# Second feed-forward in seven block products a pair of tiles, with the down product in three rounds

### What is the reference?

```python
D_MODEL, SEQ, D_FF, DEPTH = 1024, 512, 2816, 2

def swiglu(h, wg, wu, wd):
    return (jax.nn.silu(h @ wg) * (h @ wu)) @ wd

def reference(x, ...):
    for layer in range(DEPTH):
        h = rms_norm(x, ffn_norm[layer, 0])
        x = x + 0.5 * swiglu(h, ffn_w_gate[layer, 0], ffn_w_up[layer, 0], ffn_w_down[layer, 0])
        h = rms_norm(x, mix_norm[layer])
        x = x + (hybrid_mixer(h, ...) if layer % 2 == 0 else pool_mixer(h, ...))
        h = rms_norm(x, ffn_norm[layer, 1])
        x = x + 0.5 * swiglu(h, ffn_w_gate[layer, 1], ffn_w_up[layer, 1], ffn_w_down[layer, 1])
    return x
```

### What does the change do?

In the second feed-forward, the first pair of tiles stays as it was. Each of the ten others becomes a step: gate and up weights of two tiles are cut into 2 x 2 quarters (rows in halves, columns in halves), and x into quarters (feature halves by token halves). Seven products of combined quarters (Strassen, in Winograd's form) replace eight; a product is two banks' halves, 24 matmuls of 256 columns. GpSimd makes the four sums of weights a step, the sums of x once, and the low part of the seventh product. ScalarE copies three partial results out of PSUM and VectorE adds to them. Weights land as groups of 2 MB in two buffers, and `w_hi` and `w_lo` have three slots. The down product is run in three rounds, of 8, 8 and 6 blocks, after steps 3, 7 and 10, each adding to x.

```diff
+ROUNDS = (((0, 8), (1, 2, 3)), ((8, 8), (4, 5, 6, 7)), ((16, 6), (8, 9, 10)))
+STEPS = KF // 2 - 1
+FORMS = 7
+H = T // 2
+WP = KD * P
+CONV = (1,)
...
+W_AT = [n % 2 * KH2 * P for n in range(U_END)]
+W_FREE = [n - 1 for n in range(U_END)]
...
+            W_AT[U_FFN[ffn] + j] = j % 3 * WP
+            W_FREE[U_FFN[ffn] + j] = U_FFN[ffn] + j - (2 if j > 1 else 1)
...
 # TensorE
+            def form(ffn, s, m):
+                q, n = q_of(ffn, s), u_form(ffn, s, m)
+                bank = ps_s[:, (s + 1) % 2 + 2 * (m in (1, 3, 5)), :]
+                if m < 2 and s < 3:
+                    pe.wait_ge(up_scaled if m else gate_scaled, TILES_BEFORE[ffn] + s)
+                elif m == 0:
+                    pe.wait_ge(last_scaled, q - 1)
+                elif m == 1:
+                    pe.wait_ge(added, 3 * q - 3)
+                elif m == 2:
+                    pe.wait_ge(snapped, 3 * q + 1)
+                elif m == 3:
+                    pe.wait_ge(added, 3 * q + 1)
+                elif m == 4:
+                    pe.wait_ge(snapped, 3 * q + 2)
+                elif m == 5:
+                    pe.wait_ge(snapped, 3 * q + 3)
+                elif m == 6:
+                    pe.wait_ge(added, 3 * q + 2)
+                pe.wait_ge(lo_ready, n + 1)
+                for j in range(2):
+                    for k in range(4):
...
+                        last_mm = three(bank[:, j * H:(j + 1) * H], weight(w_hi, n, at, at + P), weight(w_lo, n, at, at + P),
+                                        x_hi, x_lo, m in (0, 1, 3) and j == 0 and k == 0, j == 1 and k == 3,
+                                        skip_group_check=True)
+                last_mm.then_inc(unit_done, 1)
+            def down_round(ffn, version_out, r):
...
+                pe.wait_ge(turn_lo_ready, q_of(ffn, last_step))
+                for d in range(2):
...
+                    blocks(d, range(many - 2))
+                pe.wait_ge(turn_lo_ready, q_of(ffn, last_step) + 1)
+                for d in range(2):
+                    blocks(d, range(many - 2, many)).then_inc(unit_done, 1)
...
 # ScalarE
+            def step(ffn, s):
+                q, n = q_of(ffn, s), u_form(ffn, s, 0)
+                follows = s not in [steps_[0] for _, steps_ in ROUNDS]
+                split(n + 2)
+                if follows:
+                    pair_of_silu(q - 1)
+                if s == 1:
+                    act.wait_ge(xt_lo_ready, 2 * CONV.index(ffn) + 2)
+                else:
+                    act.wait_ge(pair_product, q)
+                snapshot(ffn, s, 0, pair_gu[:, :, 0, H:T])
+                split(n + 3)
+                if follows:
+                    pair_high(ffn, s - 1)
+                split(n + 4)
+                snapshot(ffn, s, 2, pair_gu[:, :, 0, 0:H])
+                split(n + 5)
+                snapshot(ffn, s, 3, pair_gu[:, :, 1, 0:H])
+                split(n + 6)
+                split(n + 7)
+                split(n + 8)
 # VectorE
+            def step(ffn, s):
+                q, n = q_of(ffn, s), u_form(ffn, s, 0)
+                follows = s not in [steps_[0] for _, steps_ in ROUNDS]
+                if follows:
+                    scale_last(ffn, s - 1)
+                split(n + 2)
+                if follows:
+                    product(q - 1)
+                split(n + 3)
+                add_to(ffn, s, 1, pair_gu[:, :, 0, H:T])
+                split(n + 4)
+                if follows:
+                    pair_low(ffn, s - 1)
+                dve.wait_ge(added, 3 * q + 1)
+                c11 = pair_gu[:, :, 0, H:T]
+                tt(c11, c11, rstd_of(H, 2), ALU.mult).then_inc(pair_scaled, 1)
+                split(n + 5)
+                add_to(ffn, s, 4, pair_gu[:, :, 1, 0:H])
+                dve.wait_ge(lo_ready, n + 7)
+                split(n + 7)
+                add_to(ffn, s, 5, pair_gu[:, :, 0, 0:H])
+                dve.wait_ge(added, 3 * q + 3)
+                left = pair_gu[:, :, :, 0:H]
+                tt(left, left, rstd_of(0, 2, 2), ALU.mult).then_inc(pair_scaled, 1)
+                split(n + 8)
 # GpSimd
+            def s_forms(ffn, s):
+                q, n, g = q_of(ffn, s), u_form(ffn, s, 0), step_group(s)
+                follows = s not in [steps_[0] for _, steps_ in ROUNDS]
+                if s > 1 and not follows:
+                    last_low(ffn, s - 1)
+                a11, a12, a21, a22 = quarter(s, 0, 0), quarter(s, 0, 1), quarter(s, 1, 0), quarter(s, 1, 1)
+                pool.wait_ge(group_landed[g % 2], group_landed_by(ffn, g))
+                pool.wait_ge(lo_ready, u_form(ffn, s - 1, 3) + 1 if s > 1 else U_FFN[ffn] + 2)
+                tt(as_form(s1), a21, a22, ALU.add).then_inc(s_made, 1)
+                pool.wait_ge(s_made, 4 * q + 1)
+                tt(a21, a11, a21, ALU.subtract).then_inc(s_made, 1)
+                if follows:
+                    last_low(ffn, s - 1)
+                pool.wait_ge(lo_ready, n + 1)
+                pool.wait_ge(s_made, 4 * q + 2)
+                tt(a11, as_form(s1), a11, ALU.subtract).then_inc(s_made, 1)
+                pool.wait_ge(lo_ready, n + 2)
+                pool.wait_ge(s_made, 4 * q + 3)
+                tt(a12, a12, a11, ALU.subtract).then_inc(s_made, 1)
+            def last_low(ffn, s):
+                n = u_form(ffn, s, 6)
+                pool.wait_ge(hi_ready, n + 1)
+                pool.wait_ge(lo_ready, n)
+                tt(as_form(weight(w_lo, n, 0, WP)), form_source(s, 6), as_form(f32(weight(w_hi, n, 0, WP))),
+                   ALU.subtract).then_inc(lo_ready, 1)
```

More of the change, by code:

```diff
@@ L217, in build @@
             act_lo = sb("act_lo", [P, KF * T], F32R, ffn_ctx)
+        with ExitStack() as form_ctx:
+            raw_b = sb("raw_b", [P, 4 * WP], F32, form_ctx)
+            xt_hi = sb("xt_hi", [P, 4 * 4 * H], F32R, form_ctx)
+            xt_lo = sb("xt_lo", [P, 4 * 4 * H], F32R, form_ctx)
+            pair_gu = sb("pair_gu", [P, 2, 2, T], F32, form_ctx)
+            with ExitStack() as turn_ctx:
+                turn_hi = sb("turn_hi", [P, KD * T], F32R, turn_ctx)
+                turn_lo = sb("turn_lo", [P, KD * T], F32R, turn_ctx)
+            spare = sb("spare", [P, 2 * KD * T], F32, form_ctx)
         with ExitStack() as mix_ctx:
@@ L360, in build @@
         out_stored = sem("out_stored")
+        group_landed = [sem(f"group_landed{b}") for b in range(2)]
+        x_scaled = sem("x_scaled")
+        t_step = sem("t_step")
+        t_made = sem("t_made")
+        xt_hi_ready = sem("xt_hi_ready")
+        xt_lo_ready = sem("xt_lo_ready")
+        s_made = sem("s_made")
+        snapped = sem("snapped")
+        added = sem("added")
+        pair_scaled = sem("pair_scaled")
+        last_scaled = sem("last_scaled")
+        pair_silu = sem("pair_silu")
+        pair_product = sem("pair_product")
+        turn_hi_ready = sem("turn_hi_ready")
+        turn_lo_ready = sem("turn_lo_ready")
+        part_added = sem("part_added")
         ident = consts[:, C_ID:C_ID + P]
@@ L367, in build, with weight, group_at, quarter @@
         select = consts[:, C_SEL:C_SEL + 24]
+        raw_flat = raw[:, :, :].rearrange("p s w -> p (s w)")
+        s1 = raw_flat[:, 4 * WP:5 * WP]
+        def weight(w, n, first, end):
+            return w[:, W_AT[n] + first:W_AT[n] + end]
+        def group_at(g):
+            if g % 2 == 0:
+                return raw_b[:, :]
+            if g == len(GROUPS) - 1:
+                return raw_flat[:, 4 * KH2 * P - 4 * ROUNDS[2][0][1] * P:4 * KH2 * P]
+            return raw_flat[:, 0:4 * WP]
+        def quarter(s, a, kh):
+            return group_at(step_group(s)).rearrange("p (m k c) -> p m k c", m=2, k=KD)[:, :, 4 * kh:4 * kh + 4, a * P:(a + 1) * P]
+        def step_group(s):
+            return GROUPS.index(("step", s))
+        def as_form(w):
+            return w.rearrange("p (m k f) -> p m k f", m=2, f=P)
+        def form_source(s, m):
+            return {0: quarter(s, 0, 0), 1: quarter(s, 0, 1), 2: quarter(s, 0, 0), 3: as_form(s1), 4: quarter(s, 1, 0),
+                    5: quarter(s, 0, 1), 6: quarter(s, 1, 1)}[m]
+        def down_source(r, d):
+            g = GROUPS.index(("down", r, d // 4 * 4))
+            return group_at(g)[:, 0:ROUNDS[r][0][1] * 4 * P].rearrange("p (k c) -> p k c", c=4 * P)[:, :, d % 4 * P:(d % 4 + 1) * P]
+        def q_of(ffn, s):
+            return STEPS * CONV.index(ffn) + s - 1
+        def quarters_of_x(tensor):
+            return tensor[:, :].rearrange("p (t k c) -> p t k c", t=4, k=4)
+        def scaled_x(c):
+            return (pair_gu[:, :, :, :].rearrange("p a b c -> p (a b c)"), spare[:, 5 * WP:7 * WP])[c].rearrange(
+                "p (h k c) -> p h k c", h=2, k=2)
+        def differences(c):
+            return (spare[:, WP:3 * WP], pair_gu[:, :, :, :].rearrange("p a b c -> p (a b c)"))[c].rearrange(
+                "p (t k c) -> p t k c", t=4, k=2)
         def tile_of(tensor, d):
@@ L451, in load_down, with load_group @@
```

(173 more changed lines are left out.)

179 lines of the change are left out of this document (147 added, 32 removed).

### Where does the old version spend its time?

The page is one execution under the profiler, slowest core; times in us unless marked ns, Lnnn a source line. Parts: engine busy times, 40 slices in busy tenths (PEclk is TensorE's granted clock), DMA queues, the critical chain, the costliest instruction groups (busy, mean ns, idle before and its releaser), DMA issues.

```text
span 1744.6 us, 21647 instructions
## 1 busy us (share of the span) xinstructions
PE 1731.3 (99%) x8052; PEld 1415.9 (81%) x8052; DVE 821.2 (47%) x1014; ACT 576.3 (33%) x796; POOL 120.0 (7%) x115
## 2 busy tenths in 40 slices
PE   8999999999999999999999999999999999999999
PEld 6888888887876688888888888888888888888887
DVE  5544443337788554444433254444332654444323
ACT  5333333233337443333322233333222533333211
POOL 0500000112014210000001000000011000000000
PEclk9999999999999999999999999999999999999999
DMA  6333343353420033333333233333332233333331
GB/s 180 104 97 96 96 115 92 94 123 76 100 64 26 18 102 98 97 96 96 111 103 103 81 96 97 96 96 103 106 95 70 85 97 96 96 96 114 100 99 48
DMA packets 321904, 163.93 MB, mean 94 GB/s; under 512 B 15140, under 2 KB 320264, under 8 KB 321864
## 3 DMA queue, kind: packets, MB, share of 16 engines
q1 hardware_dynamic: 321288, 162.92, 32.6%
q10 hardware_dynamic: 576, 0.48, 0.1%
HBM read 160.89 MB, written 2.10 MB: 93 GB/s over the span
## 4 chain that ended last, share of the span: by engine, by line
PE 97%; DVE 1%; DMA 1%; ACT 0%; issue 0%; ACTq 0%; SPq 0%; POOL 0%; DVEq 0%
PE ps_s L546 21%; PE ps_s L547 21%; PE ps_s L548 21%; PE ps_y L546 9%; PE ps_y L547 9%; PE ps_y L548 9%; PE ps_s L855 1%; PE ps_y L884 1%; PE ps_aux L904 1%; DMA x_in<-in_x 0%; PE ps_stat L741 0%; PE ps_s L852 0%; DVE w_lo L1435 0%; PE ps_s L778 0%; DMA partner<-work 0%
## 5 line engine op out<-in xcount | busy, mean ns | idle before, releaser
L1435 DVE TENSOR_TENSOR w_lo<-raw,w_hi 128x1024 fp32r<-128x1024 f32 (+2 forms) x272 | 357.7, 1315 | 717.7 <-ACT w_hi L1073 717.4
L546 PE MATMUL ps_s<-xg_hi,w_hi 128*128 128x512 f32 x1568 | 614.6, 392 | 0.2 <-DVE w_lo L1435 0.2
L548 PE MATMUL ps_s<-xg_hi,w_lo 128*128 128x512 f32 x1568 | 610.9, 390 | 0.0
L547 PE MATMUL ps_s<-xg_lo,w_hi 128*128 128x512 f32 x1568 | 610.9, 390 | 0.0
L1073 ACT CAST w_hi<-raw 128x1024 fp32r<-128x1024 f32 (+2 forms) x274 | 306.9, 1120 | 568.5 <-PE ps_y L548 290.5
L546 PEld LDWEIGHTS ps_s<-xg_hi,w_hi 128*128 128x128 f32 x1568 | 294.6, 188 | 64.7 <-issue 1.7
L547 PEld LDWEIGHTS ps_s<-xg_lo,w_hi 128*128 128x128 f32 x1568 | 294.6, 188 | 61.7 <-issue 1.4
L548 PEld LDWEIGHTS ps_s<-xg_hi,w_lo 128*128 128x128 f32 x1568 | 294.5, 188 | 61.0
L546 PE MATMUL ps_y<-act_hi,w_hi 128*128 128x512 f32 x695 | 270.9, 390 | 0.0
L548 PE MATMUL ps_y<-act_hi,w_lo 128*128 128x512 f32 x695 | 270.7, 389 | 0.0
L547 PE MATMUL ps_y<-act_lo,w_hi 128*128 128x512 f32 x695 | 270.7, 389 | 0.0
(11 more groups left out here) (321 smaller groups left out, 942.3 us busy)
## 6 DMA issues: line engine op xcount, KB each, us to landing
raw<-in_ffn_w_gate SPq DMA_DIRECT2D x88, 512.0 KB, 3.9
raw<-in_ffn_w_up SPq DMA_DIRECT2D x88, 512.0 KB, 3.9
raw<-in_ffn_w_down SPq DMA_DIRECT2D x64, 704.0 KB, 4.5
raw<-in_hyb_w_in SPq DMA_DIRECT2D x18, 512.0 KB, 3.9
x_in<-in_x SPq DMA_DIRECT2D x8, 256.0 KB, 6.4
w_raw<-in_hyb_cmp_w SPq DMA_DIRECT2D x4, 512.0 KB, 6.3
raw<-in_hyb_w_in SPq DMA_DIRECT2D x8, 256.0 KB, 3.7
raw<-in_hyb_w_out SPq DMA_DIRECT2D x16, 128.0 KB, 2.9
```

The costliest lines, as they stand in the source:

```text
L546: mm(bank, hi, x_hi, start=first, stop=False, **kw)
L547: mm(bank, hi, x_lo, start=False, stop=False, **kw)
L548: return mm(bank, lo, x_hi, start=False, stop=last, **kw)
L1435: tt(w_lo[:, n % 2, 0:size], raw[:, n % 4, 0:size], f32(w_hi[:, n % 2, 0:size]), ALU.subtract).then_inc(lo_ready, 1)
```

### What were the times without the change?

| what | value |
|---|---|
| time, median of 3 | 1744.32 us (1744.29 to 1744.57) |
| span of the profiled execution | 1744.6 us (runs: 1744.29, 1744.57, 1744.32 us) |
| PE busy | 1731.3 us, 99% |
| DVE busy | 821.2 us, 47% |
| ACT busy | 576.3 us, 33% |
| POOL busy | 120.0 us, 7% |
| chain that ended last, share of PE | 97% |
| DMA moved | 163.93 MB, mean 94 GB/s |

### What was predicted before the run?

The prediction took TensorE to bound the second feed-forward, so matmul time counts in full. From 1744.3 us it took 16.7 for cheaper steps and added 2.5 for edge stalls: 1730.1, predicted as 1730 us, 1727 to 1737.

### Did it help?

The edit cost 1.4% of the run time.

The changed kernel takes 1770.42 us (median of 4 runs, 1769.53 to 1770.83) against 1744.44 before: ratio 1.0142, interval 1.0128 to 1.0157. The medians lie 26.0 us apart, which is the upper part of that interval (22 to 27 us). The profiled execution has a span of 1769.0 us (runs: 1770.83, 1770.29, 1770.56, 1769.53 us).

A forecast was written before the change was run, and what follows sets the result against it.

The forecast's parts named there:

- The price of the matmuls: Second feed-forward: a matmul of 256 columns takes 0.1196 us, so seven products of 24 take 20.09 us against 21.76 a pair.
- the 16.7 us expected: Saving of TensorE time in the second feed-forward, as ten of its eleven pairs of gate and up tiles change.
- The lengths of the passes added: Per pass in the steps: VectorE 1.22 us for 1,024 elements and 0.69 for 512, GpSimd 2.36 us.
- All fit: Added work per step, VectorE 14.4 us, ScalarE 11.4, GpSimd 11.8, each fits into the step's 20.1 us.
- The way to "slower": GpSimd and VectorE slow one another: GpSimd's passes at 4 us, steps some 23 us, kernel about 1758 us; slower 0.08.
- Slack of about 1 us at the tightest waits: In a step, the seventh low part, first snapshot and add ahead of the fourth product have about 1 us to spare.
- the sum: The kernel's forecast time: 1744.3 - 16.7 + 2.5 = 1730.1 us.
- The edges: Stalls expected only there: 1 to 2 us at the first step, about 1 us in the last down round.

### Why was the prediction wrong?

The forecast was 1730 us (1727 to 1737), faster than before; the kernel takes 1770.4 against 1744.4. The main cause: GpSimd's passes that read SBUF and VectorE's passes with two SBUF inputs exclude each other. With GpSimd's passes in the steps writing constants instead of reading, 2.2 us each instead of 2.4 and with the same waits, the kernel took 1740.4 us, 30 us less (0.9965 of the kernel before beside it, where the changed kernel is at 1.0142); the steps fell from 234.3 to 206.6 us.

**The price of the matmuls: right.** A matmul of 256 columns was put at 0.1196 us and a step at 20.09 us. With no reads of GpSimd in the steps, four of them took 80.63 us, 20.16 each. Ten steps at that are 16.0 of the 16.7 us expected.

**The lengths of the passes added: right one by one.** GpSimd's were put at 2.36 us and take 2.40; VectorE's at 1.22 and 0.69, and take that whenever GpSimd doesn't read.

**"All fit": the step that failed.** VectorE's 14.4 us, ScalarE's 11.4 and GpSimd's 11.8 were each compared with 20.1 us, as if the engines ran side by side. In fact nearly all of VectorE's passes have two SBUF inputs: six low parts, product, pair's low part and scaling at 1.22, one scaling at 0.69, 11.7 us in all. With GpSimd's 5 x 2.40 = 12.0 us that is 23.7 us that can't overlap, more than the step. (It is an estimate for a run of like steps: the first step behind a down round, with 2.4 us less of these passes on VectorE, still took 20.15 us, and the others 20.9 to 28.3.) Four of VectorE's passes in an inner step (from 822 to 847 us) show it: 2.93, 3.04, 2.96 and 3.42 us instead of 1.22 each, 7.5 us more; VectorE comes to 14.4 + 7.5 = 21.9 us busy, some 3 us of waits stand between, and the step takes 24.75.

The Trainium skill states this rule, in "SBUF — State Buffer", section "Who interferes with whom": a VectorE instruction with two SBUF inputs contends with a GpSimd instruction that reads SBUF, and not with one that only writes. The same section of the Trainium skill calls the shared ports an exclusive lock and says that the order of issue decides who blocks. The traces agree: turns of whole passes in both directions (GpSimd's sum of 2.4 took 3.26 us behind a VectorE pass), no effect by memsets (1,225 ns a low part beside 26 us of them in 60), none on passes with an operand in PSUM (0.68 us throughout).

**The way to "slower": the right pair of engines, the wrong victim.** The prediction told of the two engines slowing one another, as GpSimd's passes growing to 4 us and 1758 us in all, with the slower case put at 0.08. GpSimd's passes stayed at 2.4 to 3.4 us. It was mostly VectorE that waited, and VectorE's queue carries the low parts, the adds and the product on which TensorE and ScalarE wait.

The trace of the kernel before already held the exclusion, in both directions. GpSimd's sum of 512 elements, made once an output tile, took 1.47 or 1.48 us in most tiles and 1.33 in others, and all 27 of them end 1.14 to 1.16 us after the end of a VectorE pass with two SBUF inputs that they overlap. Both lengths are what waiting for that pass gives; the longer ones began 0.3 us before it ended, the shorter ones 0.2. The first two lines show one such pair. In the other two VectorE comes second, and its pass of 0.75 us takes 1.78:

```profile
986.67 0.75 DVE L1452 SCALAR_TENSOR_TENSOR xg_lo<-x_t,cols,xg_hi 128x512 fp32r<-128x512 f32 x1 [0.85 <-ACT xg_hi L1082]
987.24 1.33 POOL L1924 TENSOR_TENSOR scratch<-scratch 128x512 f32<-128x512 f32 x1 [13.34 <-ACT scratch L1091]
...
1344.56 1.53 POOL L1924 TENSOR_TENSOR scratch<-scratch 128x512 f32<-128x512 f32 x1 [10.94 <-ACT scratch L1091]
1344.86 1.78 DVE L1452 SCALAR_TENSOR_TENSOR xg_lo<-x_t,cols,xg_hi 128x512 fp32r<-128x512 f32 x1
```

**Slack of about 1 us at the tightest waits: wrong for the same reason.** The prediction laid out the order of work and found about 1 us to spare at the tightest waits. One VectorE pass held up by a GpSimd pass of 2.4 us is already beyond it. TensorE stalled for about 2 us twice a step at its worst (at the sixth product, for its low part, and at the third, for the first snapshot). Without the reads the same order of work had no stall from the second step on.

**What the stalls cost again.** TensorE's granted clock was at half for about 17 us behind the gaps, which cost some 8 us of the 33 that the steps lost; the gaps themselves were 24. No term of the sum had that.

**The edges: the start was sized too small, the last round too large.** 1 to 2 us were given to the start, where x's sums and the first pair crowd VectorE, and 1 us to the last down round. The first pair took 30.45 us instead of 21.8. With no GpSimd reads at all it still took 26.2, the first three steps 65.2 instead of 60.5, and the next feed-forward began with a new gap of 1.0: about 10 us, so that the kernel was at 1738.6 and not at 1730. Some 3.4 of these were half clock behind two gaps (in that run the granted clock was 0.66 in the mean over 654 to 659 and 667 to 672 us). Putting the root of the mean square ahead of ScalarE's scaling of x changed nothing, with the reads (1770.4) or without (1738.7). By the trace, the second product's low part stands behind the cast and low part of x's combinations in the queues; no run took those away, so the cause of this part stays open. The stall of 1 us in the last down round did not come: the three rounds took 120.1 us.

**GpSimd's help with the seventh low part is a loss.** With that pass back on VectorE the kernel took 1765.2 us, 5.2 less: 1.22 us on VectorE replace 2.40 us during which VectorE may be barred.

### What carries over to other kernels?

Work for GpSimd isn't free beside a busy VectorE. Add VectorE's passes with two SBUF inputs to GpSimd's passes that read SBUF, and compare the sum with the time of a step (here 23.7 us against 20.1, and 16.9 with copies of 1.04 us on GpSimd, which cost TensorE nothing), not each engine alone; and a pass that VectorE does in half the time can be better left there (5.2 us here). In a trace, look for a pass whose duration jumps by up to another engine's pass while its shape is the same, and set the two timelines side by side: the busy share alone (VectorE 53% over the span) shows nothing.

### What did the runs show of the hardware?

- The exclusion is by whole passes and in both directions, and a one-input copy on GpSimd takes part: a product of 1.22 us took 2.00 beside it. With such copies of 1.04 us in place of memsets the kernel took 1741.6 us instead of 1740.4, with the sums of 2.4 us 1770.4; whether the length of a turn or the second input makes that difference no run separates.
- The clock halved in parts of an otherwise full stream: behind idle gaps of TensorE of 1.1 and 2.7 us the granted clock over 677 to 683 us was 0.72 in the mean (1.2 GHz for a good half of it), while over 790 to 850 us, with 7.3 us of gaps in all, it stayed at 1.00.
- The distance between fp32r matmuls is 0.2267 us at 512 columns and 0.1196 at 256 columns, so 12 ns go to each beside its columns; halving the width and doubling the count costs 5.5%.
